# Input projection of a mixer block: order of the gate rows, the weight splits, the pooled columns and the centring of the values

### Which function is being tuned?

```python
def hybrid_mixer(x, w_in, b_i, b_f, conv_qk, head_norm_g, pool_w, pool_scale, w_out):
    z = x @ w_in
    qk = jax.nn.silu(causal_depthwise_conv(z[..., :2 * M], conv_qk))
    q, k = qk[..., :M], qk[..., M:]              # 4 heads of 128
    v = z[..., 2 * M:3 * M]
    o_pre = z[..., 3 * M:4 * M]                  # output gates
    i_pre = z[..., 4 * M:4 * M + H] + b_i        # gate rows: 8 columns
    f_pre = z[..., 4 * M + H:4 * M + 2 * H] + b_f
    u = z[..., 4 * M + 2 * H:]                   # columns that are pooled
    h = mlstm_chunkwise(q, k, v, i_pre, f_pre)
    h = (h - mean(h)) * rsqrt(var(h) + eps) * head_norm_g
    h = h * sigmoid(o_pre)
    pooled = multiscale_pool(u)                  # windows 2, 4, 8, 16: mean less the token itself
    pm = einsum('bsgc,gcd->bsgd', pooled, pool_w) * pool_scale
    return concatenate([h, pm], -1) @ w_out
```

### What does the change do?

The gate rows move from behind unit 0 to behind unit 3, and the first step of the network with them. VectorE and ScalarE split unit 2 before or at the first convolution, so that every later split stands one step sooner; units 2 and 3 are loaded ahead of some modulation weights. The units of u come before those of the output gates. The product of the pooled columns with their weights moves behind the first head's scores, its result is scaled on VectorE, and the pooled columns get a buffer of their own. VectorE centres the values behind the pooling instead of ahead of it. The fillers that keep TensorE busy in the pooling (32+12 records) go, and one of 4 calls comes.

```diff
+IN_ORDER = (0, 1, 2, 3, 4, 5, 8, 9, 6, 7)
@@ SyncE
-            for u in range(3):
-                modulation_in(u)
-            for u in range(2, RING):
-                load(ins["stream"][BASE["in"] + u])
+            load(ins["stream"][BASE["in"] + 2])
+            modulation_in(0)
+            load(ins["stream"][BASE["in"] + 3])
+            modulation_in(1)
+            modulation_in(2)
+            load(ins["stream"][BASE["in"] + 4])
@@ TensorE
             def after_qk(u):
-                if u == 0:
-                    gates()
                 if u >= 2:
                     modulation(2 * u - 4)
+                if u == 3:
+                    network(0)
+                    gates()
             def after_v(u):
                 modulation(4 + 2 * u)
-                network(u)
-            def after_o(u):
-                modulation(8 + 2 * u)
-                if u == 0:
-                    network(2)
+                network(1 + u)
...
-            project(2, f_high, x_low, bk_a, then=after_o)
             note["u"] = bk_a.filled.n
-            project(2, f_high, x_low, bk_a, then=lambda u: modulation(12 + 2 * u))
-            for g in range(4):
-                if g >= 2:
-                    keep_busy(begin(bk_d), 16 if g == 2 else 6)
-                o = begin(bk_a)
-                pe.wait_ge(s_pool, g + 1)
-                mm(o, poolw[:, g, :], mixed[:, g, :], True, True, bk_a)
+            project(2, f_high, x_low, bk_a, then=lambda u: modulation(8 + 2 * u))
             o = begin(bk_a)
-            keep_busy(o, 2)
...
+            project(2, f_high, x_low, bk_a, then=lambda u: modulation(12) if u == 0 else None)
+            keep_busy(begin(bk_d), 4)
+            def pool_weights():
+                note["pool_out"] = bk_d.filled.n
+                for g in range(4):
+                    o = begin(bk_d)
+                    pe.wait_ge(s_pool, g + 1)
+                    mm(o, poolw[:, g, :], pooled[:, g, :], True, True, bk_d)
...
             largest(0)
             scores(0)
+            pool_weights()
+            modulation(14, bk_d)
             for h in range(HEADS):
...
@@ ScalarE
+            split()
             act.wait_ge(s_csil, 1)
...
-                if n == 1:
-                    gate_rows()
...
+            network(0)
+            act.wait_ge(s_gb, 1)
+            step.inc(act.activation(rows[2], rows[2], ACT.Exp, scale=-1.0))
+            act.wait_ge(s_astep, step.at())
+            act.activation(rows[2], rows[2], ACT.Ln, bias=1.0).then_inc(s_gl, 1)
...
-            for g in range(4):
-                o = take()
-                high(f_high[:, 4 + g, :], o, ACT.Identity, scale=vcol("pool_scale", g))
-                empty(o, mixed[:, 4 + g, :], scale=vcol("pool_scale", g))
@@ VectorE
-                if n % 2 == 1:
+                if n % 2 == 1 or n == 0:
                     split()
-                if n == 1:
-                    gate_rows()
-            for n in range(3):
-                split()
-                network(n)
+            network(0)
+            gate_rows()
             split()
+            network(1)
+            split()
+            network(2)
...
-            dve.wait_ge(s_ea, note["v"] + 2 * ST)
-            for h in range(HEADS):
-                centre_values(h)
-            dve.wait_ge(s_mod, MOD_EARLY)
+            dve.wait_ge(s_sin, 3)
             ...
+            dve.wait_ge(s_ea, note["v"] + 2 * ST)
+            for h in range(HEADS):
+                centre_values(h)
+            split()
+            dve.wait_ge(s_mod, MOD_EARLY)
             for g in range(4):
-                dve.wait_ge(s_ea, note["u"] + 6 + g + 1)
-                low(mixed_low[:, 4 + g, :], mixed[:, 4 + g, :], f_high[:, 4 + g, :])
+                done(ts(mixed[:, 4 + g, :], take(), vcol("pool_scale", g), ALU.mult))
```

More of the change, by code:

```diff
@@ L87, in experts_of @@
     return 1 if p == PAIRS - 1 else 2
-ROWS_BACK = 160
+ROWS_BACK = 156
 ROOT_ROWS = ROWS_BACK + 2 * ST + 3 * KD + KD
@@ L319, in modulation_slot @@
         def modulation_slot(u):
+            if u == MOD_EARLY - 1:
+                return 1
             return u % 3 if u < MOD_EARLY else 2 + (u - MOD_EARLY) % 3
         def modulation_use(u):
+            if u == MOD_EARLY - 1:
+                return 6
             return u // 3 + 1 if u < MOD_EARLY else (6 if (u - MOD_EARLY) % 3 == 0 else 1) + (u - MOD_EARLY) // 3
@@ L346, in build @@
         x_low, mixed_low = low_region(2), low_region(5)
-        o_gate = region(3, 2048, ST)
+        o_gate = region(5, 0, ST)
+        pooled = region(3, 2048, ST)
         def values_at(t, h):
@@ L601, in modulation_in @@
                 elif u >= 3:
-                    sp.wait_ge(s_mod, u - 1 if u == MOD_EARLY else u - 2)
+                    sp.wait_ge(s_mod, u - 1 if u >= MOD_EARLY - 1 and u <= MOD_EARLY else u - 2)
                 sp.dma_start(mod_in[b].rearrange("p k n -> p (k n)"), ins["stream"][BASE["mod"] + u])\
@@ L634, in _ @@
                         modulation_in(n)
-                load(ins["stream"][BASE["in"] + u])
+                load(ins["stream"][BASE["in"] + (IN_ORDER[u] if u < len(IN_ORDER) else u)])
             for u in range(MOD_EARLY + 1, MOD_EARLY + 3):
@@ L1164, in _ @@
                     scores(h + 1)
+                if h == 0:
+                    read(bk_d)
                 head(h)
@@ L1402, in _ @@
                         taps(p // 2 + 1)
-            o = begin(bk_a)
-            mm(o[:, 0:1], ident[:], ones[:, 0:1], True, True)
-            mm(o[:, 0:1], ident[:], ones[:, 0:1], True, True, bk_a)
+            for _ in range(2):
+                o = begin(bk_a)
+                mm(o[:, 0:1], ident[:], ones[:, 0:1], True, True)
+                mm(o[:, 0:1], ident[:], ones[:, 0:1], True, True, bk_a)
             assert not owed
@@ L1761, in _ @@
             modulation_products(1)
[L1763 to L1770, removed]
             def network(n):
@@ L1777, in _ @@
             for n in range(KD):
-                act.wait_ge(s_ed, note["qk"] + n + (1 if n < 2 else 2))
+                act.wait_ge(s_ed, note["qk"] + n + 1)
                 act.activation(qk[:, n, :], conv[:, n, :], ACT.Silu).then_inc(s_qk, 1)
@@ L1795, in _ @@
                     bk.emptied.inc(ins_)
+                if u == 0:
+                    act.wait_ge(s_row, 3)
+                    act.activation(rows[3], rows[3], ACT.Exp, scale=-1.0).then_inc(s_em, 1)
                 split()
                 modulation(4 + 2 * u)
-                network(u)
+                network(1 + u)
                 modulation_products(8 + 2 * u)
                 modulation_products(9 + 2 * u)
-            for h in range(HEADS):
-                empty(take(), o_gate[:, h, :], ACT.Sigmoid)
-                if h % 2 == 1:
-                    split()
[L1805 to L1810, removed]
+            act.wait_ge(s_sin, 3)
             for g in range(4):
@@ L1814, in _ @@
                 empty(take(), u_pad[:, 16:528])
-                if g == 1:
+                if g % 2 == 1:
                     split()
-                if g % 2 == 1:
-                    modulation(11 + g)
-            for g in range(4):
-                o = take()
-                high(f_high[:, 4 + g, :], o, ACT.Identity, scale=vcol("pool_scale", g))
-                empty(o, mixed[:, 4 + g, :], scale=vcol("pool_scale", g))
+                    modulation(7 + g)
+                    modulation_products(11 + g)
+                    modulation_products(12 + g)
             o = take()
@@ L1825, in _ @@
             note["acol"] = bk.emptied.at()
+            act.wait_ge(s_mod, 13)
+            for h in range(HEADS):
+                empty(take(), o_gate[:, h, :], ACT.Sigmoid)
+                if h == 1:
+                    modulation(12)
+                    split()
             act.wait_ge(s_ea, bk.emptied.at())
@@ L1841, in _ @@
                     exps(h + 1)
+                if h == 0:
+                    for g in range(4):
+                        act.wait_ge(s_ed, note["pool_out"] + g + 1)
+                        high(f_high[:, 4 + g, :], mixed[:, 4 + g, :])
                 act.wait_ge(s_denr, h + 1)
@@ L1968, in _ @@
                 spectrum_out(p // 2, p % 2)
-            let_go(take())
+            take()
+            bk.emptied.inc(act.activation(tiny[0:1, 0, 7:8], take()[0:1, 0:1], ACT.Copy), 2)
             act.activation(tiny[0:1, 0, 6:7], zero[0:1, :], ACT.Sqrt)
@@ L2301, in _, with modulation @@
                     cur = nxt
-                do(stt(mixed[:, g, :], cur[:, 16:528], 1.0 / POOLW[g], u_pad[:, 16:528], ALU.mult, ALU.subtract))
+                do(stt(pooled[:, g, :], cur[:, 16:528], 1.0 / POOLW[g], u_pad[:, 16:528], ALU.mult, ALU.subtract))
                 do(tt(route[:, 0, 0:16], cur[:, 16:32], pool16[:, g, :], ALU.mult))
                 after()
-                tt(mixed[:, g, 0:16], route[:, 0, 0:16], u_pad[:, 16:32], ALU.subtract).then_inc(s_pool, 1)
-                if g == 1:
```

(18 more changed lines are left out.)

### What does the profiler show before the change?

The page is one execution under the profiler, slowest core; times in us unless marked ns, Lnnn a source line. Parts: engine busy times, 40 slices in busy tenths (PEclk is TensorE's granted clock), DMA queues, the critical chain, the costliest instruction groups (busy, mean ns, idle before and its releaser), DMA issues.

```text
span 2142.4 us, 26353 instructions
## 1 busy us (share of the span) xinstructions
PE 1916.1 (89%) x10376; PEld 1177.5 (55%) x10376; DVE 800.0 (37%) x1393; ACT 508.1 (24%) x876; POOL 248.4 (12%) x185
## 2 busy tenths in 40 slices
PE   8898999998989897999998999797988889797986
PEld 6776797785544466888987343242433333242433
DVE  5557463445434348657965120020111110020113
ACT  5756573331222227221224000000000000000002
POOL 2671520001101121002411000000000000000000
PEclk9899999989999999999999999999999999999999
DMA  7442541076999973313253899999999999999995
GB/s 270 177 177 80 215 158 60 1 273 248 421 423 421 416 296 147 136 40 126 71 216 158 367 414 422 413 422 414 421 417 418 420 415 422 413 422 414 420 417 197
DMA packets 123674, 630.67 MB, mean 294 GB/s; under 512 B 11691, under 2 KB 28459, under 8 KB 68940
## 3 DMA queue, kind: packets, MB, share of 16 engines
q1 hardware_dynamic: 109068, 598.65, 69.2%
q10 hardware_dynamic: 11136, 18.61, 2.3%
q0 software_dynamic: 3392, 12.32, 1.5%
HBM read 608.83 MB, written 20.71 MB: 294 GB/s over the span
## 4 chain that ended last, share of the span: by engine, by line
PE 54%; DMA 29%; DVE 7%; ACT 6%; issue 2%; POOL 2%; SPq 1%; another core or an unknown queue 0%; ACTq 0%; POOLq 0%; DVEq 0%
PE psum L888 53%; DMA arena<-in_w 16%; DMA ring<-in_w 6%; DMA ring<-in_moe 5%; DVE arena L2135 1%; DMA ring<-in_stream 1%; PE psum L886 1%; DVE weights_low L2127 1%; DVE arena L2127 1%; ACT weights_high L1693 1%; ACT arena L1734 1%; ACT arena L1675 1%; ACT ring L1734 1%; DMA x_rows<-arena 1%; POOL arena L779 0%
## 5 line engine op out<-in xcount | busy, mean ns | idle before, releaser
L888 PE MATMUL psum<-ring,arena 128*64 128x512 f32 x3048 | 695.2, 598 | 118.8 <-DMA ring<-in_w 87.6
L888 PEld LDWEIGHTS psum<-ring,arena 128*64 128x64 f32 x3048 | 229.6, 137 | 539.0 <-issue 530.9
L888 PE MATMUL psum<-arena 128*64 128x512 f32 (+5 forms) x1506 | 289.0, 456 | 28.4 <-DMA arena<-in_w 20.8
L1675 ACT ACTIVATE arena<-psum 128x512 f32<-128x512 f32 (+2 forms) x153 | 82.8, 550 | 726.5 <-PE psum L888 694.3
L888 PE MATMUL psum<-arena_low,weights_high 128*128 128x512 f32 (+1 forms) x704 | 248.4, 372 | 0.0
L888 PEld LDWEIGHTS psum<-arena 128*64 128x64 f32 (+2 forms) x1506 | 154.5, 165 | 170.8 <-issue 155.9
L888 PE MATMUL psum<-features_high_part,weights_high 128*128 128x512 f32 x576 | 227.7, 395 | 17.1 <-DVE weights_low L2127 12.7
L888 PE MATMUL psum<-features_high_part,weights_low 128*128 128x512 f32 x576 | 225.4, 391 | 0.0
L2135 DVE SCALAR_TENSOR_TENSOR arena<-psum,modp,arena 128x512 f32<-128x512 f32 x64 | 48.0, 751 | 319.4 <-PE psum L888 314.3
L2127 DVE TENSOR_TENSOR arena<-psum,arena 128x512 f32<-128x512 f32 (+2 forms) x48 | 28.9, 603 | 347.7 <-PE psum L888 255.4
L2127 DVE TENSOR_TENSOR weights_low<-ring,weights_high 128x2048 fp32r<-128x2048 f32 (+1 forms) x47 | 111.0, 2366 | 116.4 <-ACT weights_high L1693 112.6
(11 more groups left out here) (317 smaller groups left out, 1860.3 us busy)
## 6 DMA issues: line engine op xcount, KB each, us to landing
ring<-in_w SPq DMA_DIRECT2D x288, 1024.0 KB, 23.0
arena<-in_w SPq DMA_DIRECT2D x96, 1024.0 KB, 24.0
ring<-in_moe SPq DMA_DIRECT2D x93, 1024.0 KB, 18.8
ring<-in_stream SPq DMA_DIRECT2D x53, 1024.0 KB, 5.8
arena<-in_stream SPq DMA_DIRECT2D x16, 1024.0 KB, 4.9
in_spectra<-ring ACTq DMA_DIRECT2D x8, 1024.0 KB
ring<-in_spectra SPq DMA_DIRECT2D x8, 1024.0 KB, 5.9
y_places<-arena ACTq DMA_DIRECT2D x15, 512.0 KB, 8.4
```

Of the source, the lines that this page charges most:

```text
L888: ins_ = pe.matmul(o, lhs, rhs, start=start, stop=stop)
L1675: bk.emptied.inc(act.activation(dst, o, func, **more))
```

### How long did it take before?

| what | value |
|---|---|
| median of 3 runs | 2140.49 us |
| profiled execution, its own time | 2144.15 us |
| its span | 2142.4 us |
| mean granted TensorE clock | 0.979 |
| PE busy | 1916.1 us (89%) |
| DVE busy | 800.0 us (37%) |
| ACT busy | 508.1 us (24%) |
| POOL busy | 248.4 us (12%) |
| DMA queue 1, share of 16 engines | 69.2% |
| chain that ended last | PE 54%, DMA 29%, DVE 7%, ACT 6% |

### What happened to the run time?

The edit hardly moved the run time (-0.21%).

| | before | after |
|---|---|---|
| median of 18 runs each | 2141.51 us | 2136.47 us |
| ratio after to before | | 0.9979, 95% interval 0.9972 to 0.9987 |
| profiled execution, its span | 2142.4 us | 2136.7 us |
| mean granted TensorE clock | 0.979 | 0.979 |

The kernel is faster by 0.21%, 4.5 us by the ratio (2.8 to 6.0 us), where 20 us were forecast; the time lies 0.5 us above the range that was given (2109 to 2136 us). The page of the kernel after says that what is missing was not lost to more work: PE is as busy as it was in total, ACT 6 us less and DVE 7 us more.

A forecast was written before the change was run, and what follows sets the result against it. TensorE was taken to set the end, with gaps waiting for the two splitting engines. Gains of 11 and 11 us, less 2 us, gave 2140.5 - 20 = 2120.5 us; predicted 2121 us, range 2109 to 2136.

The forecast's parts named there:

- Two gains of 11 us each: Shorter gaps on TensorE at queries and keys, 11 us, and a shorter pooling stretch before the first head's row maximum, 11 us.
- the first sentence of the forecast: Where the change acts, TensorE sets the end; what follows keeps its order, so a closed gap reaches the end nearly whole.
- Gap of queries and keys: TensorE's waits of 3.22 and 9.72 us plus 3 us of low clock: 16 us, a third expected back, 11 gained.
- The 3 us counted for the low clock behind the gap: After unit 3's wait, clock 0.54 over 60 to 70 us on 6.6 us of work; an estimated 3 us to gain.
- The gate rows' own 7 us only move: Queries and keys: the gate rows' own 7 us are moved, not saved, so they count as no gain.
- Tail: Projection's end to first head's row maximum, 17 us: less 2 for last sigmoids and 4 for pool products, 11 gained.
- 17 less 2 us: The 17 us from projection's end to the first head's row maximum go, except about 2 us for the last sigmoids.
- The four pool products: Near 6 us of TensorE work moved behind the scores, a third taken to be covered, so 4 us counted.
- Centring under the output gates costs nothing while VectorE stays ahead: VectorE's centring of the values, moved under the output gates, was counted at no cost provided VectorE stays ahead.
- The way to the other side: ScalarE and GpSimd become the limit, TensorE waits at every unit at low clock: 2145 us; slower had chance 0.07.
- The 2 us set aside "for modulation sums that are now wanted sooner": A deduction of 2 us from the 22 us sum, because modulation sums are needed earlier after the change.

### Why was the prediction wrong?

The changed kernel takes 2136.5 us, 4.5 us (0.21%) less than before, where 2121 us were forecast with a range from 2109 to 2136. The direction was right and the size was more than four times too large. Two gains of 11 us each were counted, less 2 us. By the traces 8.0 us were won before the values (the third part of the projection), 10.7 us were lost from there to its last product, and 9.3 us were won behind it: 6.6 us at the second head's row maximum, and 4.5 us at the end by the medians.

**What failed is the first sentence of the forecast**, that TensorE sets the end in this stretch and a gap closed there reaches the end nearly whole. From the values to the output gates the time is set by a chain of the three small engines. ScalarE splits weights, scales modulation weights and empties banks; VectorE does the gate rows, the sine's argument and the pooling, on which ScalarE waits; GpSimd adds the modulation units, on which loads and the next products wait. TensorE's 8.0 us lead at the values shrank to 1.1 us behind them and to -2.7 us at the end of the projection. Three things show that a lead of TensorE alone is worth nothing there. In seven traces with the same order of ScalarE's steps up to this point the values began between 66.0 and 70.4 us, and the next hand-over, where TensorE needs a bank that ScalarE has emptied, came at 83.8 to 85.8 us in all of them. With ScalarE emptying the value banks sooner, TensorE was 6.5 us further at 127 us and no further at the attention's start, since the columns of u were handed on at the same times. And with half of ScalarE's products for eight modulation units left out and TensorE's work untouched, the first layer norm came 4.6 us sooner, and the ratio to the kernel before went from 0.9979 to 0.9937.

**Gap of queries and keys: 11 us forecast, 8.0 us measured** (values begin at 70.4 instead of 78.4 us), and 8.8 to 13.1 us in nine further traces with the same code up to there, so on TensorE this term was right within what traces differ. The 3 us counted for the low clock behind the gap did not come in the changed kernel's trace: behind stops of 0.48 and 1.47 us it was 0.57 over 44 to 52 us. "The gate rows' own 7 us only move" was true of TensorE (7.06 us, 8.75 us where the clock was low) and was said of it alone. Their steps on VectorE and ScalarE, with ScalarE waiting, moved too, into the stretch where the values must be emptied. ScalarE was 9.8 us ahead at the split behind the last convolution step (71.1 against 81.0 us) and 1.0 us at the first products behind the values (97.8 against 98.9 us). TensorE met that as stops of 2.0 and 3.2 us with the clock near half behind each, 0.60 over 84 to 92 us and 0.57 over 105 to 113 us.

**Tail: 11 us forecast, and 9.3 us measured between the last product and the second head's row maximum** (12.4 instead of 21.7 us). The way to the first head's row maximum shrank by 14.7 us, where 17 less 2 us were forecast: right. The four pool products, now behind the first scores, were counted with 4 us, as 6 us covered by a third. They took 3.9 us, and a wait of 0.9 us was covered. What the sum had left out is what came with them: 1.3 us for the sums of modulation unit 14, put behind them, and 1.0 us for the scores, which ran at a low clock (0.64 over 167 to 169 us, 0.51 over 169 to 171). So the first to the second maximum took 9.75 instead of 4.33 us.

**"Centring under the output gates costs nothing while VectorE stays ahead"** missed what the reordering does to the pooling. Before, VectorE pooled from 160 us on, behind a wait for the last of GpSimd's sums, which ended at 158.9 us. Now it pools from 122 to 147 us while GpSimd adds, and both hold each other up: the third column took 7.3 instead of 3.2 us, the first 4.3 instead of 1.7. ScalarE waits 4.4 and 7.4 us for columns of u to be pooled, with splits, products and gates behind. This is the main cause on the pooling side and it is shown: with most of GpSimd's adds for six units left out, and every wait kept, the third column took 3.6 and the first 2.1 us, ScalarE emptied the gate rows' columns ('acol') 6.3 us sooner, the first layer norm's sums began 5.5 us sooner, and the ratio to the kernel before was 0.9946 (0.9932 to 0.9960) instead of 0.9979. The loads came sooner too, but in the changed kernel ScalarE waits for none between 70 us and acol; up to 1.4 us of the gain behind acol can be theirs. It shows with nothing left out as well: with the products of four units moved ahead on ScalarE, and the value banks emptied sooner, the first column was pooled while GpSimd stood still, in 1.7 us. The Trainium skill, GPSIMD Engine Reference, § Key points, says that GpSimd shares its SBUF interfaces with VectorE and contends with VectorE instructions that have two SBUF inputs. The trace agrees: a 128x16 tensor_tensor with two such inputs took 2.37 us beside GpSimd's adds, and 0.16 us with them thinned out.

With the front half alone (gate rows behind unit 3, splits and loads sooner, the order of gates and pooling as before) the ratio to the kernel before was 0.9947 (0.9933 to 0.9960), at least as good as the whole change. The pooling half took 3.5 us off between the last product and the second maximum (12.4 against 15.9 us), and the last product came 4.5 us later for it (162.8 against 158.4 us): its sum is 1 us lost by the traces (second maximum at 175.2 against 174.2 us), which is no more than two traces differ by themselves. So the pooling half brought nothing of its 11 us that these traces can tell; that it cost something is not shown.

**The way to the other side** was named rightly, ScalarE and GpSimd with 16 modulation units to scale and add as the limit, with TensorE stopping in the low clock. It had a chance of 0.07, with both gains lost and 5 us on top. In the event both gains were there, at the values and in the tail, and the 10.7 us lost between them, half of the 22 us counted, went this way. The 2 us set aside "for modulation sums that are now wanted sooner" are the term that should have held the 10.7 us.

What stays open: whether the difference between the front half alone and the whole change at the end (0.9947 against 0.9979) is real. The traces show only 0.9 us of it at the first layer norm, what follows scatters by 9 us from trace to trace, and the two were run in different sessions. What the low clock costs at the end by itself was not tested either: fillers put into the second stop held the clock at 1.00 and took as long as they gave back. The front half was not tried with other places for the gate rows, so which of the moves in it would be worth keeping alone isn't shown.

### What carries over to other kernels?

A gap on the matrix engine is worth its length only if the engine that feeds and empties it has moved by as much: follow the lead on that engine too, instruction by instruction, up to the next hand-over, before counting it. When a block of small steps is moved, it moves on all engines, and its waits with it. When VectorE's work with two SBUF inputs is shifted under other work, look first at what GpSimd does in the new place, and take the longer of the two durations from the rows there. And take a lead from more than one trace: the same code reached the same instruction 5 us sooner or later here.

### What did the runs show of the hardware?

VectorE instructions with two SBUF inputs stretch while GpSimd adds: three additions of 128x527 took 2.18 us before the change with GpSimd idle, 4.81 us with it adding, and 5.74 us in the run with a second buffer; a scalar_tensor_tensor of 128x512 took 0.69 alone and 1.67 us beside it. The small ones end with GpSimd's instruction: the 128x16 tensor_tensor that took 2.37 us ended at 126.05 us, and the add beside it at 126.02. Two SBUF inputs are not the only case: a tensor_scalar of 128x4, with one, took 2.33 us in the kernel before (148.43 us, beside an add that ended within 0.02 us of it) and 0.17 us at 158.96 us. GpSimd pays as well: an add of 128x512 took 1.26 us in most places and 3.21 us at 108.05 us, beside VectorE's split of a unit (2.72 us instead of 2.29).

```profile
108.05 3.21 POOL L792 TENSOR_TENSOR arena<-arena 128x512 f32<-128x512 f32 x1
```

The clock fell behind stops of 2 to 3 us. With 28 filler calls from 101.7 to 108.1 us, over the second stop and past it, it stayed at 1.00; 20 of them at 79 to 84 us, with 0.76 us of idle time behind them, did not hold it (0.64 over 84 to 92 us). In the changed kernel's trace it also fell with no stop worth the name, at 62 and at 136 us, behind matmuls of one column, 33 rows or four rows: from 138 to 140 us it was 0.50 with TensorE busy throughout. But the same instructions did not bring it down in eight of the ten traces at 60 to 70 us (1.00 against 0.83), so these rows give no rule.

ScalarE changed its function tables four times between 79 and 93 us of the changed kernel, 1.28 us each, and the next activation began within 0.02 us of the load's end or waited for VectorE:

```profile
79.74 1.28 ACT L1794 ACT_TABLE_LOAD   x1
81.23 0.63 ACT L1794 ACTIVATE arena<-arena 4x512 f32<-4x512 f32 x1 [0.21 <-DVE arena L2144]
81.88 1.28 ACT L1796 ACT_TABLE_LOAD   x1
83.17 0.63 ACT L1796 ACTIVATE arena<-arena 4x512 f32<-4x512 f32 x1
```
